# A trunk step on one core: output projections from split operands, and the entry of the second mixer with its norm factor applied to results

### What does this kernel compute?

```python
def rglru_mixer(...):                       # layer 0
    ...
    y = (h.astype(x_n.dtype) * gate) @ w_out
    return y, new_buf, h[:, -1].astype(x_n.dtype)

def shared_kv(h, pos, kv_norm, w_dkv, ckv_norm, w_kr):
    hn = rmsnorm(h, kv_norm)
    c = rmsnorm(hn @ w_dkv, ckv_norm)
    kr = rope(hn @ w_kr, pos)
    return c, kr

def mla_queries(x_n, pos, w_dq, q_norm, w_uq, w_uk):   # layer 1
    q = (rmsnorm(x_n @ w_dq, q_norm) @ w_uq).reshape(...)
    ...
# layer 1, after attention over the cached pages and the new latents
yp = op.reshape(bp, sp, N_HEADS * V_HEAD) @ mla_w_o[lb]
# each layer
hp = hp + yp
hp = hp + peer_ffn(rmsnorm(hp, ln_ffn[l]), *pw)
```

### What does the change do?

`w_out` and `w_o` use the split form too: ScalarE makes `hi`, GpSimd `lo` of each half-tile of weights, ScalarE and VectorE make `YH`/`YL` and `AOH`/`AOL` of the input, and TensorE forms three fp32r products for each chunk instead of one float32 product. `XNK` and `XM` are `X` times gain only, made as the chunks of `X` come; `kv` runs chunk by chunk over four banks ahead of norm 2, and the norm factor `RTK` multiplies the results of `kv` and `w_dq` as VectorE takes them out of PSUM. Norm 3 stands between the third and the fourth tile of `w_dq`. The pages are asked for after the first four tiles of `w_dq` and of `w_uq`.

```diff
-    if _name[:-1] in ("wq", "u", "v"):
+    if _name[:-1] in ("wq", "u", "v") or _name in ("w_out", "w_o"):
...
+                for s in range(SLOTS):
+                    if before:
+                        sp.wait_ge(*last_use(before, COUNT[before] - SLOTS + s))
+                    if before or s:
+                        load(t0 + s, s)
                 if phase == "w_dq":
                     sp.wait_ge(table_in, 16)
                     load_pages(0)
                     load_pages(1)
                 if phase == "w_uq":
                     load_pages(2)
                     load_pages(3)
-                for s in range(SLOTS):
-                    if before:
-                        sp.wait_ge(*last_use(before, COUNT[before] - SLOTS + s))
-                    if before or s:
-                        load(t0 + s, s)
...
-            def add_and_norm(phase, xin, come, k):
-
-                project(phase, xin, come=come, follow=lambda t: norm_chunk(k, t - 2) if t >= 2 else None)
+            def add_and_norm(phase, xh, xl, come, k):
+
+                for t in range(DC):
+                    pe.wait_ge(proj_evac, EVAC[phase] + t - 3)
+                    for half in range(2):
+                        h, r = hi[(2 * t + half) % 4], lo[(2 * t + half) % 4]
+                        pe.wait_ge(lo_ready, SPLIT[phase] + 2 * t + half + 1)
+                        for c in range(4 * half, 4 * half + 4):
+                            if come is not None and t == 0:
+                                pe.wait_ge(come, c + 1)
+                            w = slice((c % 4) * P, (c % 4 + 1) * P)
+                            out = ps[t % SLOTS][:, 0:TOK]
+                            pe.matmul(out, h[:, w], xh[:, c, :], start=c == 0, stop=False)
+                            pe.matmul(out, h[:, w], xl[:, c, :], start=False, stop=False)
+                            mm = pe.matmul(out, r[:, w], xh[:, c, :], start=False, stop=c == DC - 1)
+                        mm.then_inc(mm_done, 1)
+                    if t >= 2:
+                        norm_chunk(k, t - 2)
...
-            norm(2)
             for s in range(4):
                 full("kv", 0, s)
+            for k, c in enumerate(CHUNK_ORDER):
+                pe.wait_ge(xn_ready, XN_KV + k + 1)
+                if k == 0:
+                    pe.wait_ge(x_ready, 4)
+                for s in range(4):
+                    mm = pe.matmul(ps[KV_BANK[s]][:, 0:TOK], raw[s][:, c * P:(c + 1) * P], XNK[:, c, :],
+                                   start=k == 0, stop=k == DC - 1)
+                    if k == DC - 1:
+                        mm.then_inc(proj_done, 1)
+            norm(2)
+            for t in range(4):
+                full("w_dq", 0, t)
+                if t == 3:
+                    pe.wait_ge(kv_free, 1)
+                    norm(3)
                 for c in range(DC):
-                    pe.wait_ge(xn_ready, XN_KV + c + 1)
-                    mm = pe.matmul(ps[s][:, 0:TOK], raw[s][:, c * P:(c + 1) * P], XNK[:, c, :],
+                    if t == 0:
+                        pe.wait_ge(xn_ready, XN_MIX1 + c + 1)
+                    mm = pe.matmul(ps[DQ_BANK[t]][:, 0:TOK], raw[t][:, c * P:(c + 1) * P], XM[:, c, :],
                                    start=c == 0, stop=c == DC - 1)
                 mm.then_inc(proj_done, 1)
-            norm(3)
-            pe.wait_ge(kv_free, 1)
-            project("w_dq", XM, come=(xn_ready, XN_MIX1))
...
                 for c in range(DC):
+                    if c < DC - 2:
+                        split_half(out, c + 2, 0)
+                        split_half(out, c + 2, 1)
                     act.wait_ge(proj_evac, added + c + 1)
                     act.activation(SQF[:, c, :], X[:, c, :], ACT.Square).then_inc(sq_ready, 1)
...
             for c in range(DC):
+                if c >= DC - 2:
+                    split_half("w_out", c - DC + 2, 0)
+                    split_half("w_out", c - DC + 2, 1)
                 act.wait_ge(proj_evac, EVAC["w_gate"] + c + 1)
                 act.activation(GATE[:, c, :], GATE[:, c, :], ACT.Gelu_apprx_tanh).then_inc(gate_ready, 1)
+                if c >= 2:
+                    high_y(c - 2)
+            high_y(DC - 2)
+            high_y(DC - 1)
...
+            for k in range(4):
+                split_half("w_o", k // 2, k % 2)
             s_out(3)
             s_back(3)
...
                     dve.tensor_tensor(X[:, c, :], X[:, c, :], ps[CHUNK_BANK[k]][:, 0:TOK], ALU.add).then_inc(x_ready, 1)
+                    if k:
+                        gained(XNK, CHUNK_ORDER[k - 1], G_KV, k)
...
-            inv_rms(2, D)
-            scaled(XNK, X, G_KV, DC, xn_ready)
-            scaled(XM, X, G_MIX1, DC, xn_ready)
-
+            for c in range(DC):
+                dve.tensor_scalar(XM[:, c, :], X[:, c, :], gains[:, G_MIX1 + c:G_MIX1 + c + 1], None, ALU.mult)\
+                    .then_inc(xn_ready, 1)
+            inv_rms(2, D, RTK)
+
+            dve.wait_ge(proj_done, PLAIN["kv"] + 4)
+            for s in range(LC):
+                dve.tensor_tensor(CR[:, s, :], ps[KV_BANK[s]][:, 0:TOK], RTK[:], ALU.mult).then_inc(cr_ready, 1)
...
-                low_parts(0, 2)
+                low_parts(0, 4)
```

More of the change, by code:

```diff
@@ L149, in build @@
         RV = at("RV", HL + 2720, [P, TOK])
+        RTK = at("RTK", HL + 3008, [P, TOK])
         SQF = at("SQF", NX, [P, DC, TOK])
@@ L172, in build @@
         CV = at("CV", 31656, [P, DC, (1 + DB) * HIST])
+        RTM = at("RTM", 31872, [P, TOK])
+        YH = at("YH", 5040, [P, DC, TOK], F32R)
+        YL = at("YL", 12600, [P, DC, TOK], F32R)
         HB = at("HB", 0, [P, P, SEQ])
@@ L239, in build @@
         QRC = at("QRC", M2 + 2304, [P, HEADS // 2, TOK])
+        AOH = at("AOH", M2, [P, DC, TOK], F32R)
+        AOL = at("AOL", M2 + 2304, [P, DC, TOK], F32R)
         OL = at("OL", M1 + 1024, [P, LC, HEADS, NSAMP])
@@ L249, in build @@
         M4 = M3 + 6144
-        XNK = at("XNK", M4, [P, DC, TOK])
+        XNK = at("XNK", M2, [P, DC, TOK])
         KN = at("KN", M4, [P, HEADS // 2, SEQ])
@@ L306, in build @@
         gate_ready = sem("gate_ready")
+        yh_ready, yl_ready, aoh_ready, aol_ready = map(sem, ("yh_ready", "yl_ready", "aoh_ready", "aol_ready"))
         lowx_ready, h_summed = sem("lowx_ready"), sem("h_summed")
@@ L309, in build @@
             "k_done", "k_evac", "vv_done", "vv_evac", "ao_ready", "ot_done"))
+        cr_ready = sem("cr_ready")
         y_fin, qs_ready, kv_free = sem("y_fin"), sem("qs_ready"), sem("kv_free")
@@ L319, in build @@
         PLAIN, EVAC = {}, {}
-        n = 0
+        n = evacuated = 0
         for name, k in [("w_x", 8), ("w_gate", 8), ("w_out", 8), ("kv", 4), ("w_dq", 4),
                         ("w_uq", 8), ("q_lat", 4), ("v_up", 1), ("w_o", 8)]:
-            PLAIN[name] = n
-            EVAC[name] = n - COUNT["kv"] if "kv" in PLAIN and name != "kv" else n
-            n += k
+            PLAIN[name], EVAC[name] = n, evacuated
+            n += 0 if name in SPLIT else k
+            evacuated += 0 if name == "kv" else k
         def last_use(phase, k):
@@ L409, in norm_chunk @@
                 if c == 0:
-                    pe.wait_ge(ones_ready, k + 1)
+                    pe.wait_ge(ones_ready, ONES_AT[k])
                 pe.wait_ge(sq_ready, N_BEFORE[k] + c + 1)
@@ L413, in norm_chunk @@
                 one, sq = (onesF, SQF) if k in FFN_NORMS else (ones, SQ)
-                mm = pe.matmul(ps[7][:, 0:TOK], one[:], sq[:, c, :], start=c == 0, stop=last)
+                mm = pe.matmul(ps[SUM_BANK[k]][:, 0:TOK], one[:], sq[:, c, :], start=c == 0, stop=last)
                 if last:
@@ L670, in _ @@
             pe.wait_ge(const_in, 16 * 3)
-            add_and_norm("w_out", Y, (y_ready, 0), 1)
+            add_and_norm("w_out", YH, YL, yl_ready, 1)
             experts(0)
-            norm(2)
             for s in range(4):
                 full("kv", 0, s)
+            for k, c in enumerate(CHUNK_ORDER):
[13 more added lines that the diff above has]
+                    norm(3)
                 for c in range(DC):
-                    pe.wait_ge(xn_ready, XN_KV + c + 1)
-                    mm = pe.matmul(ps[s][:, 0:TOK], raw[s][:, c * P:(c + 1) * P], XNK[:, c, :],
+                    if t == 0:
+                        pe.wait_ge(xn_ready, XN_MIX1 + c + 1)
+                    mm = pe.matmul(ps[DQ_BANK[t]][:, 0:TOK], raw[t][:, c * P:(c + 1) * P], XM[:, c, :],
                                    start=c == 0, stop=c == DC - 1)
                 mm.then_inc(proj_done, 1)
-            norm(3)
-            pe.wait_ge(kv_free, 1)
-            project("w_dq", XM, come=(xn_ready, XN_MIX1))
+            pe.wait_ge(proj_evac, EVAC["w_dq"] + 1)
             pe.wait_ge(ct_ready, 1)
@@ L695, in _ @@
                     pe.wait_ge(k_evac, t - 1)
+                else:
+                    pe.wait_ge(proj_evac, EVAC["w_dq"] + 2 + t)
                 out = ps[5 + t % 2]
@@ L876, in _ @@
```

(125 more changed lines are left out.)

### What does the profiler show before the change?

One profiled execution on the slowest core, in us unless ns is written; L12 is line 12 of the kernel. 1 busy time (PEld: TensorE's weight loads), 2 busy tenths in 40 slices (PEclk: granted clock), 3 DMA queues, 4 the chain that ended last, 5 costly groups with the idle time before them and its releaser, 6 DMA issues.

```text
span 2021.3 us, 38831 instructions
## 1 busy us (share of the span) xinstructions
PE 1981.1 (98%) x11872; PEld 1723.2 (85%) x11872; DVE 1467.2 (73%) x3413; ACT 996.0 (49%) x2066; POOL 886.4 (44%) x743
## 2 busy tenths in 40 slices
PE   8999999999999999998998999999999999999998
PEld 6799999999988888887665699999999998888886
DVE  6536995888878878886215235995888878877887
ACT  3445556444455555554114245557444455555554
POOL 1067998776662211220000066998766662211220
PEclk9999999999999999999998999999999999999999
DMA  4354555444459988885726054555444458887884
GB/s 176 128 186 141 184 187 177 145 146 142 139 200 318 310 283 274 299 297 210 288 86 209 33 179 143 184 181 185 147 144 140 142 191 302 312 302 264 297 289 154
DMA packets 118468, 410.00 MB, mean 203 GB/s; under 512 B 14786, under 2 KB 15970, under 8 KB 117634
## 3 DMA queue, kind: packets, MB, share of 16 engines
q1 hardware_dynamic: 95664, 333.75, 46.7%
q0 software_dynamic: 18432, 67.12, 10.9%
q10 hardware_dynamic: 4306, 8.34, 1.2%
HBM read 407.37 MB, written 1.66 MB: 202 GB/s over the span
## 4 chain that ended last, share of the span: by engine, by line
PE 60%; issue 24%; POOL 15%; POOLq 0%; DVE 0%; ACT 0%; DMA 0%; SPq 0%; DVEq 0%; ACTq 0%
PE ps L581 32%; POOL lo L1814 14%; PE ps L542 12%; PE ps L544 6%; PE ps L555 6%; PE ps L470 1%; PE ps L469 1%; PE ps L471 1%; POOLq L1813 0%; DMA X<-in_x 0%; POOL SQ L1790 0%; ACT rows L1064 0%; POOLq L1818 0%; DVE XT L1520 0%; PE ps L612 0%
## 5 line engine op out<-in xcount | busy, mean ns | idle before, releaser
L1814 POOL TENSOR_TENSOR lo<-raw,hi 128x512 fp32r<-128x512 f32 x576 | 741.4, 1291 | 456.1 <-ACT hi L919 417.0
L919 ACT ACTIVATE hi<-raw 128x512 fp32r<-128x512 f32 x1088 | 654.5, 624 | 438.9 <-PE ps L544 243.6
L581 PE MATMUL ps<-hi,WH 128*128 128x512 f32 x1024 | 398.7, 389 | 0.0
L581 PE MATMUL ps<-lo,WH 128*128 128x512 f32 x1024 | 398.4, 389 | 0.0
L581 PE MATMUL ps<-hi,WL 128*128 128x512 f32 x1024 | 398.4, 389 | 0.0
L542 PE MATMUL ps<-XHL,hi 128*128 128x512 f32 x1056 | 383.3, 402 | 0.0
L1476 DVE TENSOR_TENSOR lo<-raw,hi 128x512 fp32r<-128x512 f32 x512 | 332.6, 689 | 0.7 <-ACT hi L919 0.7
L544 PE MATMUL ps<-XHL,lo 128*128 128x256 f32 x1056 | 295.9, 280 | 0.0
L470 PE MATMUL ps<-XHL,hi 128*128 128x256 f32 x992 | 281.5, 284 | 0.0
L471 PE MATMUL ps<-XHL,lo 128*128 128x256 f32 x992 | 279.7, 282 | 0.0
L469 PE MATMUL ps<-XHL,hi 128*128 128x256 f32 x992 | 278.1, 280 | 0.7 <-POOL lo L1814 0.7
(11 more groups left out here) (297 smaller groups left out, 2801.3 us busy)
## 6 DMA issues: line engine op xcount, KB each, us to landing
raw<-in_stream SPq DMA_DIRECT2D x592, 512.0 KB, 3.4
pg<-in_pool SPq DMA_DIRECT2D x64, 320.0 KB, 5.3
SK<-in_sk ACTq DMA_DIRECT2D x2, 1024.0 KB, 8.0
X<-in_x SPq DMA_DIRECT2D x4, 288.0 KB, 5.0
wg<-in_wg ACTq DMA_DIRECT2D x1, 1024.0 KB, 6.8
rows<-in_u_rows,SE POOLq DMA_INDIRECT x64, 5.2
rows<-in_v_rows,SE POOLq DMA_INDIRECT x64, 5.7
wukn<-in_wukn ACTq DMA_DIRECT2D x1, 1024.0 KB, 5.5
```

What stands on the lines that cost most here:

```text
L581: mm = pe.matmul(ps[4 + 2 * half + nb][:], w[s % 2][:, t], x[k % 4][:], start=first and n == 0, stop=last and n == 2, skip_group_check=True)
L919: act.activation(hi[k % 4][:], raw[s][:, half * HALF:(half + 1) * HALF], ACT.Copy)\
L1814: pool.tensor_tensor(lo[k % 4][:], raw[k // 2][:, half], hi[k % 4][:].bitcast(F32), ALU.subtract)\
```

### How long did it take before?

| | |
|---|---|
| time, median of 3 (lowest, highest) | 2023.52 us (2019.47, 2023.61) |
| the profiled execution: time, span | 2023.11 us, 2021.3 us |
| granted TensorE clock, mean | 0.991 |
| PE busy | 1981.1 us (98%) |
| PEld busy | 1723.2 us (85%) |
| DVE busy | 1467.2 us (73%) |
| ACT busy | 996.0 us (49%) |
| POOL busy | 886.4 us (44%) |
| DMA | 410.00 MB, mean 203 GB/s |

### What did the forecast say?

TensorE, busy 98% of the span, was taken to bound the kernel; 2023.5 less 8.5 us for the output projections and 9 us for the second mixer's entry gave 2006 us, range 2001 to 2013.

### Faster or slower?

Faster: a run takes 0.55% less time than it did.

The changed kernel takes 2011.69 us (median of 4, 2009.31 to 2011.94) against 2023.55 us before (median of 4, 2019.47 to 2023.61): ratio 0.9945, 95% interval 0.9932 to 0.9958. It is faster by 0.55% or 11.9 us, where 17.5 us had been forecast; 2011.7 lies inside the stated range of 2001 to 2013, near its slow end. The two profiled executions took 2023.11 and 2009.31 us; the second is the fastest of its four (the other three took 2011.5 to 2011.9), so that the traces differ by 13.8 us.

What follows compares the result with a forecast made beforehand.

Steps and rivals of the forecast that it cites:

- Three split products of a chunk take 0.40 us, a tile 3.2, and GpSimd keeps up with 2.6.: Output projections: a tile falls from 3.88 to 3.2 us, 10.9 us over 16 tiles; GpSimd's low parts need 2.6 us.
- 2.4 us off for the starts: Output projections: deduction because the last input chunks reach TensorE only after ScalarE and VectorE split them; net gain 8.5 us.
- ScalarE sends two outputs before it splits the third tile.: First layer's output projection: ScalarE's two output transfers precede the third tile's split; counted within the 2.4 us deduction.
- the same 1.2 us off: Start of w_o: its share of the 2.4 us deducted for last attention-output chunks being split before reaching TensorE.
- The entry: 9.8 us, less 0.8 for the lower clock or late weights.: Second mixer's entry: kv starts without its wait, w_dq and norm 3 end near 982.6 instead of 992.4; net 9 us.
- The strongest way to the other side: Output projections: four half-tile buffers force splitting and multiplying in turn, 16 tiles lose 50 us, time 2065; slower given 0.03.

### Why was the prediction right in direction and 5.7 us too fast?

The main cause of the outcome: the kernel is faster by the 10.8 us that the new entry of the second mixer gave and the 5.45 us that the split of w_o gave in the two traces, both more than forecast; it missed the forecast because the split of w_out made its stage 2.8 us longer (37.84 us for 35.03), where 4.25 us had been expected to go. There GpSimd's low parts block VectorE just while it makes the last chunks of Y: with these low parts cut to 32 columns the stage took 34.46 us. The forecast had 2023.5 - 8.5 - 9 = 2006 us; the measured medians are 2023.55 and 2011.69. In the two traces, which differ by 13.8 us, the account is exact: -0.4 ahead of w_out, +2.8 at w_out, -10.8 at the entry, -5.45 at w_o, and no stage elsewhere changed by over 0.02 us. The 0.4 us ahead of w_out are chance as far as is known: this stretch took 79.2 to 80.2 us over all seven traces.

- **"Three split products of a chunk take 0.40 us, a tile 3.2, and GpSimd keeps up with 2.6."** Right for six of eight tiles: 3.68 us from tile to tile with the norm. From the third tile of w_out to wq the changed kernel takes 23.15 us, by that pace.
- **"2.4 us off for the starts", 1.2 for each layer. This is the step that failed.** It was the term for the last chunks of the input reaching TensorE through ScalarE and VectorE, and it held nothing for a VectorE slowed by GpSimd. At w_out the first two tiles took 14.7 us (79.19 to 93.88) where two tiles take 6.4: 8.3 us lost, not 1.2. Of them 3.8 us are PE waiting for YL (the low part of Y, the input of w_out, which VectorE makes), 0.7 waiting for the third tile's low part, and 2.8 the lower clock that followed the waits:

```profile
79.19:85.09 5.90, 2.60 (x17) 2.10 (x15) 5.42 (x10) 1.81 (x5) 2.70 (x2) 0.97 0.73 260
85.09:91.65 6.56, 6.03 (x24) 5.68 (x24) 4.23 (x26) 0.44 (x1) 0.00 (x0) 0.50 0.10 30
91.65:93.88 2.23, 1.51 (x12) 1.30 (x11) 0.65 (x2) 2.14 (x5) 1.43 (x2) 1.00 0.00 0
```

  Those are windows of the changed kernel (length; busy us and count of PE, PEld, DVE, ACT, POOL; granted clock; DMA). PE was busy for 2.6 of the first 5.9 us, then ran for 6.6 us at a granted clock of 0.50, which is 1.2 GHz, and its eight chunks took 6.0 us in place of 3.2. The remaining 0.9 us are not taken apart. A second trace with whole low parts, of the kernel with one wait moved, shows the same course: 4.1 us of waits for YL, and 7.3 us at a granted clock of 0.53 from the second of them on.
- **Why VectorE was late.** A product of 32 columns with both operands in SBUF took 1.25 us beside a GpSimd low part, and 0.18 to 0.24 when the low parts of the first two tiles were cut to 32 columns. With that cut the wait for YL fell from 3.8 to 0.95 us, the granted clock stayed at 1.00, and the stage fell from 37.84 to 34.46 us. The Trainium skill, page "SBUF — State Buffer", section "Who interferes with whom", states that a VectorE instruction with two SBUF inputs contends with a GpSimd instruction that reads SBUF, and that whichever issues first holds the shared ports for its whole length. The trace agrees: the blocked product of 32 columns ended 0.05 us behind GpSimd's low part, both times. The prediction asked only whether GpSimd is fast enough, not whom it stops.
- **"ScalarE sends two outputs before it splits the third tile."** Named rightly, and small only because the block hid it: moving ScalarE's wait for the output DMAs behind its loop over the tiles brought 0.7 us alone and 2.3 us once the low parts were short. Both together brought the stage to 32.18 us, below the 35.02 of a plain w_out, and the kernel to 2002.21 us beside 2022.27 for before.
- **w_o, the same code and the same 1.2 us off.** Its stage with v_up fell by 5.45 us, more than the 4.25 allowed, and a part of that is luck. The start did cost something: from v_up to the first product of w_o it took 3.43 us for 2.79, 0.64 of the 1.2 us allowed, because the high and low parts of the last piece are made from PSUM one after the other (0.38 and 0.42 us). The other parts are made during attention, whose stage took 136.43 us before and after. From there to wq it was 31.84 us for 37.93, a gain of 6.09 where eight tiles at the full clock give 5.45: both traces had a granted clock of 0.80 over the first third of w_o, and the shorter form lost less by it (an estimate: 2.3 us for 2.9, against 29.55 and 35.02 us at the full clock). The size isn't settled. Between the kernel with the entry alone, whose plain w_o was granted 1.00 throughout, and the one with w_o split too, which was granted 0.88 over its first 12.8 us, the gain was 3.5 us, less than was forecast. GpSimd made its four first low parts from 1126.09 to 1131.06 us, while VectorE had nothing to make for TensorE, so that the block of w_out did not come about here.
- **The entry: 9.8 us, less 0.8 for the lower clock or late weights.** Measured 10.0 us up to the end of w_dq and 10.8 up to the products for VV, the values. Nothing of the 0.8 was needed: kv ran at the full clock (15.77 us for 17.80), and the weights of w_dq were there when norm 2 ended. The entry alone, with both projections plain, took the same 50.30 us and gave a ratio of 0.9954 (0.9936 to 0.9971). The waits that went were both for VectorE: 5.59 us for the scaled input of kv and 1.87 us ahead of norm 3. With the 2.0 us that kv ran faster they make 9.5 of the 10.0 us, which speaks for the moved factor; what the later requests for pages add was not tried apart.
- **The strongest way to the other side**, splitting and multiplying one after another at 7 us a tile, did not come about in any trace.

In terms of the traces: forecast net for w_out +4.25 and measured -2.8, 7.1 us missing; w_o 1.2 and the entry 1.8 us better than forecast, and 0.4 us ahead of w_out: 17.5 - 7.1 + 1.2 + 1.8 + 0.4 = 13.8. The medians differ by 11.9 us, and the 1.9 us between the two figures are not located.

### What carries over to other kernels?

When work moves to GpSimd, look not only at whether it keeps up, but at which VectorE instructions that read SBUF run beside it, and whether one of them feeds the critical engine. Those with both inputs in SBUF were held here, and so was a product of one SBUF tile with a column of gains (1.46 us for 0.37); those with an operand in PSUM were not. Four low parts of 1.3 us, in the wrong 6 us, cost 3.4 us and made the split slower than the plain stage by 2.8, where it was 0.6 faster with low parts of 32 columns. A wait at a stage's start can cost twice on TensorE, once as idle time and once as half clock behind it, and it need not: here 3.8 us of waits were followed by 6.6 us at half clock, while a wait of 2.9 us in the kernel with short low parts (PE busy 2.5 of 5.4 us) was followed by a full clock. And a second wait can lie under the first: the output DMA cost 0.7 us as long as VectorE was blocked, and 2.3 us when it was not.

### What did the runs show of the hardware that was not expected?

A blocked VectorE instruction shows no idle time in the profile; it shows as a longer instruction (1.25 us for 0.18). PE's waits for it stand in the list as 3.8 us for YL, a tile of VectorE's, and nothing there names the GpSimd instruction that held VectorE up. The two things to compare are the durations of one line over its executions, and what GpSimd runs beside the long ones.

The clock varied from execution to execution of one kernel, and the times with it: of eight executions of the kernel before on one chip, the three with a mean granted clock of 0.994 took 2017.8 to 2019.4 us, and the five with 0.991 or 0.992 took 2021.5 to 2026.0. In the traces the difference lies in attention and at the start of w_o: the stage from VV to v_up took 136.43 us before and after, 138.16 with the entry alone (whose attention has the same products) and 134.76 with short low parts and the moved wait. The other changed stages repeat closely: 35.02 or 35.03 us for a plain w_out in three traces, 50.30 or 50.31 us for the new entry in six. The intervals of the ratios are 0.26 to 0.46% wide, 5 to 9 us; the stages between marks of the same instructions told apart what whole times could not.
